# A subtraction moved from GpSimd to VectorE, and a scaling moved up in ScalarE's order

**Profiler page.** One profiled execution on the slowest core, in us unless ns is written; L12 is line 12 of the kernel. 1 busy time (PEld: TensorE's weight loads), 2 busy tenths in 40 slices (PEclk: granted clock), 3 DMA queues, 4 the chain that ended last, 5 costly groups with the idle time before them and its releaser, 6 DMA issues. The chain is left out here.

```text
span 2540.5 us, 38069 instructions
## 1 busy us (share of the span) xinstructions
PE 2395.2 (94%) x13236; PEld 2092.4 (82%) x13236; DVE 1977.1 (78%) x3470; ACT 1299.6 (51%) x2640; POOL 791.9 (31%) x735
## 2 busy tenths in 40 slices
PE   6999999999999999989999998986899979999997
PEld 5779877898889888989999998975788867777775
DVE  8887688868895989378888886887888757767776
ACT  4343434334343434278888887982222245455543
POOL 1100000000000000036666642134444226777776
PEclk9999999999999999999999998998999989999998
DMA  3655356435545464677777738887988563543441
GB/s 136 205 154 161 107 189 182 140 136 190 163 119 180 160 189 112 184 247 230 247 249 257 240 84 248 291 255 165 219 186 192 160 234 91 139 114 108 130 123 54
DMA packets 288940, 442.85 MB, mean 174 GB/s; under 512 B 83552, under 2 KB 178928, under 8 KB 281968
## 3 DMA queue, kind: packets, MB, share of 16 engines
q1 hardware_dynamic: 275536, 396.63, 51.9%
q0 software_dynamic: 13216, 43.81, 6.9%
HBM read 288.57 MB, written 152.84 MB: 174 GB/s over the span
## 5 line engine op out<-in xcount | busy, mean ns | idle before, releaser
L2158 PE MATMUL psum<-w_piece,blk_hi 128*128 128x512 f32 x1792 | 563.8, 396 | 28.6 <-DVE mst L1994 12.3
L2158 PEld LDWEIGHTS psum<-w_piece,blk_hi 128*128 128x128 f32 x1792 | 340.6, 191 | 102.8 <-DVE blk_lo L1957 19.6
L2158 PE MATMUL psum<-w_piece,blk_lo 128*128 128x512 f32 x896 | 353.1, 394 | 0.0
L1024 POOL DMA_DIRECT2D wt_in<-in_w_out x16 | 11.4, 715 | 983.1 <-SPq L811 983.1
L1816 DVE CUSTOM_DVE_ANT_0 prob<-psum,bias 128x640 f32<-128x640 f32 (+4 forms) x256 | 199.3, 778 | 74.1 <-issue 73.5
L1200 ACT ACTIVATE wop_hi<-w_raw 128x512 fp32r<-128x512 f32 x272 | 165.2, 622 | 142.5 <-DVE w_raw L1554 108.5
L1329 ACT ACTIVATE prob<-prob,small 128x640 f32<-128x640 f32 (+4 forms) x256 | 204.0, 797 | 61.4 <-DVE small L1816 61.4
L2158 PE MATMUL psum<-xs_lo_b,wop_hi 128*128 128x512 f32 x528 | 206.8, 392 | 0.0
L1832 DVE TENSOR_TENSOR pt_lo<-psum,pt_hi 128x640 fp32r<-128x640 f32 (+4 forms) x256 | 199.2, 778 | 4.1 <-ACT pt_hi L1338 4.1
L2158 PEld LDWEIGHTS psum<-w_piece,blk_lo 128*128 128x128 f32 x896 | 171.1, 191 | 36.5
L2158 PE MATMUL psum<-xt_hi,wop_hi 128*128 128x512 f32 x480 | 188.3, 392 | 8.7 <-DVE wop_lo L1560 5.9
(11 more groups left out here) (236 smaller groups left out, 6406.6 us busy)
## 6 DMA issues: line engine op xcount, KB each, us to landing
w_raw<-in_w_blocks SPq DMA_DIRECT2D x152, 256.0 KB, 4.4
qk_d<-stage_out SPq DMA_DIRECT2D x72, 512.0 KB, 4.5
v_d<-stage_out SPq DMA_DIRECT2D x64, 320.0 KB, 2.3
bq_d<-stage_out SPq DMA_DIRECT2D x64, 256.0 KB, 4.2
g_d<-stage_out SPq DMA_DIRECT2D x64, 256.0 KB, 2.3
bq<-bq_d SPq DMA_DIRECT2D x32, 512.0 KB, 5.6
r_c<-r_d SPq DMA_DIRECT2D x32, 512.0 KB, 13.6
mix_d<-mst SPq DMA_DIRECT2D x32, 512.0 KB, 3.5
```

Source lines behind the costliest of these rows:

```text
L1024: pool.dma_start(wt_in[:, kh, :, :], w[row:row + P, :].rearrange("p (j h c) -> p j h c", h=2, c=256)[:, :, c, :]).then_inc(wt_loaded, 16)
L2158: return pe.matmul(dst, lhs, rhs, start=start, stop=stop)
```

**Starting point.**

| what | value |
|---|---|
| time, median of 3 runs | 2545.55 us (2542.3 to 2549.47) |
| profiled execution, its own time | 2542.3 us |
| its span in the profile | 2540.5 us |
| PE busy | 2395.2 us, 94% |
| DVE (VectorE) busy | 1977.1 us, 78% |
| ACT (ScalarE) busy | 1299.6 us, 51% |
| POOL (GpSimd) busy | 791.9 us, 31% |
| from 2100 to 2500 us: PE / DVE / ACT / POOL busy | 381.6 / 286.9 / 212.3 / 291.1 us |
| granted PE clock from 2100 to 2500 us | 0.99 of full speed |

**Computes.**

```python
    mix = jnp.concatenate([ya, yb], axis=-1) @ w_out[i]
    h = DN_ALPHA * x + mix
    h = h + jax.nn.sigmoid(h @ w_ple_gate[i]) * (p[i] @ w_ple_proj[i])
    x = layer_norm(h, ln_g[i], ln_b[i])
```

**Modification.** The low part of the p tile (`p_tile_lo`, one subtraction of 128x512 per turn) leaves GpSimd's program and stands in VectorE's, between `block_lo(q + 1, 0)` and `part_sum(q, 0)`. In ScalarE's program `scale_x(p + 2)` moves from behind `sigmoid(p, 0)` to the place between `snap_first(q)` and `copy_a21(p + 1)`. Semaphores, loads and sizes stay the same.

```diff
--- before.py
+++ after.py
@@ -1162,19 +1162,11 @@
                                ).then_inc(wp_split, 1)
             for b in W_BY_POOL[1]:
                 w_pool_lo(1, b)
-
-            def p_tile_lo(p):
-                pool.wait_ge(p_hi_done, p + 1)
-                pool.tensor_tensor(p_lo[:, :, :], p_raw[:, :, :], p_hi[:, :, :].bitcast(f32), ALU.subtract
-                                   ).then_inc(p_split, 1)
-
             pool.wait_ge(ln_loaded, 32)
             for p in range(C_PAIRS):
                 if p > 0:
                     add_ple(p - 1, 0)
                     refine(p - 1)
-                p_tile_lo(p)
-                if p > 0:
                     scale_shift(p - 1, (1, 0))
                 if p + 2 < C_PAIRS:
                     join_h(p + 2)
@@ -1494,6 +1486,8 @@
                 if p == 0:
                     w_block_hi(1, 5)
                     w_block_hi(1, 6)
+                if p + 2 < C_PAIRS:
+                    scale_x(p + 2)
                 if more:
                     copy_a21(p + 1)
                 if p > 0:
@@ -1510,8 +1504,6 @@
                     block_hi(q + 1, 2)
                     block_hi(q + 1, 3)
                 sigmoid(p, 0)
-                if p + 2 < C_PAIRS:
-                    scale_x(p + 2)
                 if more:
                     block_hi(q + 1, 4)
                 sigmoid(p, 1)
@@ -1993,6 +1985,11 @@
                     dst, x0, x1 = c12, c12, p7_p3
                 dve.tensor_tensor(dst, x0, x1, ALU.add).then_inc(part_summed, 1)
 
+            def p_tile_lo(p):
+                dve.wait_ge(p_hi_done, p + 1)
+                dve.tensor_tensor(p_lo[:, :, :], p_raw[:, :, :], p_hi[:, :, :].bitcast(f32), ALU.subtract
+                                  ).then_inc(p_split, 1)
+
             def gate_ple(p, n):
 
                 r, c = ((1, 1), (1, 0), (0, 0), (0, 1))[n]
@@ -2113,6 +2110,7 @@
                 if more:
                     token_sum(q + 1, 0)
                     block_lo(q + 1, 0)
+                p_tile_lo(p)
                 if p == 0:
                     w_block_lo(1, 6)
                 part_sum(q, 0)
```

**Estimate beforehand.** The last stage's turn was taken as set by a loop through four engines, not PE (95% busy). Twelve waiting loads cost 12 x 2.5 = 30 us, the subtraction gaining at most 0.1 us per loop: 2575 us, 2558 to 2592.

**After the run.** New time over old: 1.0155, so slower.

The changed kernel took 2585.05 us (median of 4 runs, 2578.72 to 2590.04) against 2544.43 us for the kernel before (4 runs); the ratio is 1.0155, with a 95% interval from 1.0128 to 1.0183. The profiled execution took 2587.77 us, with a span of 2586.0 us.

The account below looks back on a forecast made before the run.

Parts of the forecast that it names:

- The main cause: Last stage, ScalarE: x lands at 2307.3, scale_x ends at 2309.2, so copy_a21 starts 3.1 us late, mid-loop.
- The new loop: Last stage: the loop goes from shift over store, load of x, scale_x to copy_a21, no longer hanging on the join.
- Its size for scale_x: Last stage: twelve loads wait for a freed slot, 12 x 2.5 = 30 us; late turns lose nearer 2 us.
- The turns of the kernel before: Last stage, from about 2070 us to the end: sixteen turns of 27.4 to 28.5 us each.
- The subtraction on GpSimd was hidden: p_lo, 1.29 us on POOL, runs while POOL would wait for normalize; removing it gains the loop 0.1 us at most.
- The step that failed: p_lo on DVE should take about 0.7 us, in a stretch where DVE waits for PE.
- The strongest way to the other side: x lands before ACT asks (5.6 us minimum), scale_x fits 3.66 us idle, POOL 1.29 us lighter: about 2540 us; faster 0.06.

**Why the prediction was right, and where it was not.**

**The main cause, as predicted: scale_x now waits, in the middle of the loop that sets the turn, for an x that has not landed.** The changed kernel is 1.55% slower (interval 1.28 to 1.83), 39 us. With scale_x moved alone the kernel lost 1.14% (1.00 to 1.29), 29 us, and ScalarE sat idle for 70.8 us in twelve turns until x landed. It needs both parts. With the wait for x alone at the new place the kernel lost 0.41% (0.28 to 0.54), 10 us; with 1.57 us of other work alone at that place it lost nothing (ratio 0.9990). The idle time in front of copy_a21 can take the work, but once the landing of x ends that idle time, the whole 1.9 us of scaling stand behind it: 0.8 us per turn for the landing and 1.8 for the scaling. With scale_x moved alone a turn took 30.64 us instead of 28.0.

**The new loop was named rightly.** The prediction said that the turn would go over the store of the normalized rows, the load of x, scale_x and copy_a21, and no longer over the join. The chain of waits of the changed kernel has just these links: 2.7 to 3.4 us for the store, 8.9 to 10.6 us for the load, then scale_x and copy_a21, root and its refinement, normalize (1.25 us), scale and shift.

**Its size for scale_x: 30 us predicted, 29 measured, in part by luck.** It was made of twelve loads times 2.5 us, as the middle between 3.1 us in the early turns and about 2 us in the late ones, where the join lands later. Both ends were off, in opposite directions: with scale_x moved alone the first four turns took 2.7 us each more than before, and the last four 2.9 us. The loss did not sink in the late turns. The load of x lands later there too: in the changed kernel after 9.3 to 10.6 us in the last four of the chain, 9.1 to 9.6 in the first four. The turns of the kernel before were given as 27.4 to 28.5 us; two of the twelve took 29.0 and 29.4.

**The subtraction on GpSimd was hidden, as predicted.** It ran while GpSimd would have waited for the first half of normalize. Where it is gone, GpSimd waits 1.36 us for normalize instead, so nothing was to be had there: with the subtraction on VectorE, behind GpSimd's refinement of the root, the kernel took the time of before (ratio 0.9992).

**The step that failed: that the subtraction is free on VectorE.** The prediction looked at whether VectorE had time for its 0.68 us. It had; but not at what GpSimd does in that time. Moved alone, the subtraction cost 0.28% (0.17 to 0.39), 7 us: in each of the 15 turns that refine a root it fell on a refinement step of GpSimd, on 128x2 numbers, and in 13 of them this was the same step, which took 0.70 us instead of 0.21. Normalize waits for that step, so each turn grew from 28.0 to 28.56 us, and 0.49 of these 0.56 us are the step. With one wait that puts the same subtraction behind the refinement, the step was back at 0.21 us and the kernel at the time of before (ratio 0.9992, 0.9981 to 1.0004). So it is the overlap that costs, not the work on VectorE. This term was put at nothing in the sum: 2575 us were predicted, and 2585 measured.

The Trainium skill, in "SBUF — State Buffer", section "SBUF: two separate sides", says that VectorE and GpSimd share one pair of SBUF ports, that a VectorE operation with two inputs in SBUF contends for it with a GpSimd operation that reads SBUF, and that whichever starts first has it for the whole instruction while the other "fully blocks". The trace agrees: the 128x2 step started 0.06 us after the subtraction with both inputs in SBUF and ended 0.08 us after it, and steps under a subtraction with one input in PSUM kept their 0.2 us. That the ports are the reason is the page's word; the runs show that the overlap is.

**The strongest way to the other side**, by the prediction, was that x lands in time, after 5.6 us, the shortest such load seen. That did not happen. That value belonged to a load outside the busy turns; the twelve that matter took 8.9 to 10.3 us before and 8.9 to 10.6 after.

The parts add up to 29 + 7 = 36 us of the 39, within the interval of the result. In the profiled executions, the twelve turns grew by 31.6 us with scale_x moved, by 6.6 with the subtraction moved, and by 38.9 with both.

TensorE's granted clock fell along with its longer idle times, but did not make the loss. In the middle of the stage it was 0.96 and 0.94 of full speed (2130 to 2350 and 2350 to 2510 us) against 1.00 and 0.98 before (2130 to 2320 and 2320 to 2500 us). TensorE waited 40 us in the stage for the join, so it had time to spare, and the chain of waits over the twelve turns holds none of its instructions.

**What to carry to other kernels.**

Before an instruction is moved up in an in-order engine's program, look up when the data it waits for lands, not only whether the engine is idle there: idle time can hold work, but it cannot hold a wait that ends later than the one that ends it now. A load whose slot is freed late in a loop closes a loop of its own (store, load, first use), and the first use belongs where that loop still has slack. When work goes from GpSimd to VectorE, compare it also with what GpSimd runs at that moment: a tiny step on the critical path can be held for most of the length of the large one (here 0.49 us, under a subtraction of 0.68).

**What the runs showed of the hardware.**

A 128x2 GpSimd operation that takes 0.21 us took 0.70 us when it started 0.06 us into a 0.68 us VectorE subtraction with both inputs in SBUF; so in 14 of 15 turns of the changed kernel, and in 13 of 15 with the subtraction moved alone. In the three turns that are left it was another 128x2 operation, which took 0.66 us instead of 0.18. It took 0.21 us again in every turn when the subtraction came 0.5 us later.

It works in the other direction too. VectorE's subtraction of `s4raw` and `blk_hi`, both in SBUF, takes 0.68 us at the least. In 13 of 15 turns of the changed kernel it took 2.9 to 3.1 us and ended after both halves of GpSimd's addition. Before, and with the subtraction of p moved alone, it took 1.3 us in most turns and ended soon after the first half; what decides between the two is not shown. One such turn of the changed kernel, from GpSimd's and from VectorE's timeline:

```profile
2319.89 2.99 POOL L1104 TENSOR_TENSOR hb<-hb,sg 128x512 f32<-128x512 f32 x2
```

```profile
2320.35 3.09 DVE L1949 TENSOR_TENSOR blk_lo<-s4raw,blk_hi 128x512 fp32r<-128x512 f32 x1 [0.62 <-ACT blk_hi L1416]
```

It ended 0.56 us after GpSimd. So in these pairs the operation that started second ended only after the other, whichever engine it was on: the 128x2 step was 0.49 us longer, the subtraction 2.4. The second loss cost nothing here: the chain of waits of the changed kernel holds none of VectorE's instructions in the twelve turns.
